# The pairwise chunk products of an RWKV-7 mixer with stationary and moving operands swapped, one bank for each product

**Profile.** The page is one execution under the profiler, slowest core; times in us unless marked ns, Lnnn a source line. Parts: engine busy times, 40 slices in busy tenths (PEclk is TensorE's granted clock), DMA queues, the critical chain, the costliest instruction groups (busy, mean ns, idle before and its releaser), DMA issues. The chain is left out here.

```text
span 2945.6 us, 42487 instructions
## 1 busy us (share of the span) xinstructions
PE 2810.8 (95%) x16610; PEld 2359.1 (80%) x16610; DVE 1609.1 (55%) x2432; ACT 1058.8 (36%) x1793; POOL 614.3 (21%) x494
## 2 busy tenths in 40 slices
PE   8989999999999999999999999999898998999998
PEld 6769876878888766757788888976787898999986
DVE  5865556365543464934533337965344456566643
ACT  4354343432222323252423224544344233422223
POOL 2430110121100221440100003344355000121101
PEclk9989899999999999989999999998899999999999
DMA  4200221122232312202232222210000122222221
GB/s 156 88 8 8 94 93 58 58 86 94 94 99 95 110 65 66 93 8 86 87 96 98 94 93 73 87 37 1 6 2 1 44 93 72 79 95 93 94 93 65
DMA packets 60307, 210.62 MB, mean 72 GB/s; under 512 B 7926, under 2 KB 8566, under 8 KB 59990
## 3 DMA queue, kind: packets, MB, share of 16 engines
q1 hardware_dynamic: 58934, 207.39, 21.3%
q10 hardware_dynamic: 1184, 0.59, 0.1%
HBM read 205.84 MB, written 2.10 MB: 71 GB/s over the span
## 5 line engine op out<-in xcount | busy, mean ns | idle before, releaser
L272 PE MATMUL ps<-normed_hi,slab_hi 128*128 128x264 f32 (+2 forms) x2568 | 869.5, 339 | 27.7 <-DVE normed_lo L576 13.4
L274 PE MATMUL ps<-normed_hi,slab_lo 128*128 128x264 f32 (+2 forms) x2568 | 853.2, 332 | 0.0
L273 PE MATMUL ps<-normed_lo,slab_hi 128*128 128x264 f32 (+2 forms) x2568 | 852.2, 332 | 0.0
L153 ACT ACTIVATE slab_hi<-ring 128x1024 fp32r<-128x1024 f32 x376 | 397.2, 1057 | 967.4 <-PE ps L274 954.5
L157 DVE TENSOR_TENSOR slab_lo<-ring,slab_hi 128x1024 fp32r<-128x1024 f32 x360 | 481.4, 1339 | 385.3 <-ACT slab_hi L153 384.8
L272 PEld LDWEIGHTS ps<-normed_hi,slab_hi 128*128 128x128 f32 x2568 | 487.1, 190 | 96.2 <-issue 34.9
L273 PEld LDWEIGHTS ps<-normed_lo,slab_hi 128*128 128x128 f32 x2568 | 487.2, 190 | 52.4 <-issue 4.3
L274 PEld LDWEIGHTS ps<-normed_hi,slab_lo 128*128 128x128 f32 x2568 | 485.7, 189 | 49.3
L272 PE MATMUL ps<-hidden_hi,slab_hi 128*128 128x512 f32 x560 | 220.8, 394 | 5.6 <-DVE hidden_lo L223 5.6
L274 PE MATMUL ps<-hidden_hi,slab_lo 128*128 128x512 f32 x560 | 222.7, 398 | 0.0
L273 PE MATMUL ps<-hidden_lo,slab_hi 128*128 128x512 f32 x560 | 221.4, 395 | 0.0
(11 more groups left out here) (573 smaller groups left out, 3999.1 us busy)
## 6 DMA issues: line engine op xcount, KB each, us to landing
ring<-in_stream SPq DMA_DIRECT2D x376, 512.0 KB, 3.3
h<-in_x SPq DMA_DIRECT2D x8, 256.0 KB, 5.8
mix_y<-in_sgu_b SPq DMA_DIRECT2D x1, 1024.0 KB
out_features<-ffn_hidden SPq DMA_DIRECT2D x2, 512.0 KB, 3.2
xn<-in_c_recip_count SPq DMA_DIRECT2D x1, 512.0 KB, 3.5
rwkv_a<-in_mem SPq DMA_DIRECT2D x1, 512.0 KB, 4.1
rwkv_b<-in_mem SPq DMA_DIRECT2D x1, 512.0 KB, 5.1
sgu_ln<-in_sgu_ln SPq DMA_DIRECT2D x1, 512.0 KB
```

The source lines that it names most:

```text
L153: self.nc.scalar.activation(self.hi[:, n % PARTS, :], self.ring[:, n % SLOTS, :], ACT.Copy).then_inc(self.hi_ready, 1)
L272: nc.tensor.matmul(to, lhsT[0], rhs[0], start=start, stop=False)
L273: nc.tensor.matmul(to, lhsT[0], rhs[1], start=False, stop=False)
L274: return nc.tensor.matmul(to, lhsT[1], rhs[0], start=False, stop=stop)
```

**Starting point.**

| what | value |
|---|---|
| median of 3 launches | 2946.93 us (2944.77 to 2949.73) |
| the profiled execution | 2946.93 us, span 2945.6 us |
| TensorE matmul busy | 2810.8 us (95%) |
| TensorE weight load busy | 2359.1 us (80%) |
| VectorE busy | 1609.1 us (55%) |
| ScalarE busy | 1058.8 us (36%) |
| mean granted TensorE clock | 0.970 |

**Task.**

```python
def wkv7_scan(r, decay, k, v, a_vec, b_vec):
    def step(s, inp):
        r_t, w_t, k_t, v_t, a_t, b_t = inp
        sa = jnp.einsum('bhvk,bhk->bhv', s, a_t)
        s = (s * w_t[:, :, None, :] + sa[..., None] * b_t[:, :, None, :]
             + v_t[..., None] * k_t[:, :, None, :])
        y = jnp.einsum('bhvk,bhk->bhv', s, r_t)
        return s, y
    ...

# in rwkv7_mixer
    y = wkv7_scan(r, decay, k, v, -kk, kk * a)
```

**Change tried.** The block-diagonal tile becomes the stationary operand (128 columns) and the token vectors of one chunk the moving one (64 columns). The two heads of a pair then land in the two halves of the partitions, and a product fills one bank, so four products of a pair have a bank each and only the fifth reuses one. The r blocks are replaced by k blocks. The loop over pairs moves outside the loop over products on TensorE and VectorE; the first product and its mask are in another order. `akT` holds one pair instead of two, and the second pair's masking into it waits for the first pair's products with v (`w_filled`). VectorE adds the identity and makes the first `amask` of a pair right after that pair's products.

```diff
-        a_blocks, b_blocks, r_blocks = prod, amask, inv
-        akT = K.buf(local, "rwkv_akT", [P, PAIRS, 2, NCH, CH])[CH:P]
+        a_blocks, b_blocks, k_blocks = prod, amask, inv
+        akT = K.buf(local, "rwkv_akT", [P, 2, NCH, CH])[CH:P]
...
-        def mask(n):
-            return masks_in[0:CH, n * CH:(n + 1) * CH].unsqueeze(1).to_broadcast((CH, NCH, CH))
+        def mask(n, o):
+            return masks_in[half[o], n * CH:(n + 1) * CH].unsqueeze(1).to_broadcast((CH, NCH, CH))
...
-        products = ((b_t, a_blocks, a_ready), (k_t, a_blocks, a_ready), (a_t, b_blocks, b_ready), (b_t, r_blocks, r_ready), (k_t, r_blocks, r_ready))
-
-        def pair(q, n):
-            return two_banks(q, 2 * (n % 2))[0:CH]
+        products = ((a_blocks, b_t, a_ready), (b_blocks, a_t, b_ready), (k_blocks, a_t, k_ready), (b_blocks, r_t, b_ready), (k_blocks, r_t, k_ready))
...
             def _(pe):
                 warm(K, 0, 4)
-                for n, (tokens, heads, ready) in enumerate(products):
-                    for q in range(PAIRS):
+                for q in range(PAIRS):
+                    for n, (lhs, rhs, ready) in enumerate(products):
                         pe.wait_ge(ready, 2 * (q + 1))
-                        if n >= 2:
-                            pe.wait_ge(drained[q], 2 * (n - 1))
+                        if n == 4:
+                            pe.wait_ge(drained[q], 2)
                         for c in range(NCH):
-                            last = nc.tensor.matmul(pair(q, n)[:, c, :], tokens[:, q, c * CH:(c + 1) * CH], heads[:, q, c, :], start=True, stop=True)
+                            last = nc.tensor.matmul(bank(q, n % 4)[:, c, :], lhs[:, q, c, :], rhs[:, q, c * CH:(c + 1) * CH], start=True, stop=True)
                         last.then_inc(filled[q], 1)
                 for q in range(PAIRS):
 
-                    pe.wait_ge(drained[q], 10)
+                    pe.wait_ge(drained[q], 8)
                     for o in range(2):
                         h = 2 * q + o
                         for c in range(NCH):
-                            last = nc.tensor.matmul(bank(q, 1 + 2 * o)[0:CH, c, :], akT[:, q, o, c, :], v_tok[:, c, h * HD:(h + 1) * HD], start=True, stop=True)
+                            last = nc.tensor.matmul(bank(q, 1 + 2 * o)[0:CH, c, :], akT[:, o, c, :], v_tok[:, c, h * HD:(h + 1) * HD], start=True, stop=True)
                         last.then_inc(w_filled[q], 1)
-                for q in range(PAIRS):
                     pe.wait_ge(firstT[q], 1)
+                    pe.wait_ge(drained[q], 10)
                     pe.wait_ge(w_out[q], 2)
...
             def _(dve):
...
-                for n, m in enumerate((3, 1, 0, 2, 2)):
-                    for q in range(PAIRS):
+                for q in range(PAIRS):
+
+                    for n, m in enumerate((0, 3, 1, 2, 2)):
                         dve.wait_ge(filled[q], n + 1)
+                        if n == 2 and q:
+
+                            dve.wait_ge(w_filled[q - 1], 2)
                         for o in range(2):
-                            to = (blocks(invT, q, o), akT[:, q, o], blocks(amat, q, o), rb[:, 2 * q + o], rk[:, 2 * q + o])[n]
-                            nc.vector.tensor_tensor(to, pair(q, n)[:, :, half[o]], mask(m), ALU.mult).then_inc(drained[q], 1)
-                for q in range(PAIRS):
+                            to = (blocks(amat, q, o), blocks(invT, q, o), akT[:, o], rb[:, 2 * q + o], rk[:, 2 * q + o])[n]
+                            nc.vector.tensor_tensor(to, bank(q, n % 4)[half[o]], mask(m, o), ALU.mult).then_inc(drained[q], 1)
                     dve.wait_ge(drained[q], 10)
                     nc.vector.tensor_tensor(invT[:, q], invT[:, q], K.ident.unsqueeze(1).to_broadcast((P, NCH, P)), ALU.add).then_inc(firstT[q], 1)
...
             def _(act):
-                for to, src, ready, zero, count in ((a_blocks, a_t, a_ready, zeroed, 1), (b_blocks, b_t, b_ready, zeroed_too, 1), (r_blocks, r_t, r_ready, zeroed, 2)):
+                for to, src, ready, zero, count in ((a_blocks, a_t, a_ready, zeroed, 1), (b_blocks, b_t, b_ready, zeroed_too, 1), (k_blocks, k_t, k_ready, zeroed, 2)):
```

More of the change, by code:

```diff
@@ L1436, in rwkv_chunk_stage @@
         inv, invT, amask = (K.buf(local, n, [P, PAIRS, NCH, P]) for n in ("rwkv_inv", "rwkv_invT", "rwkv_A_level"))
-        a_blocks, b_blocks, r_blocks = prod, amask, inv
-        akT = K.buf(local, "rwkv_akT", [P, PAIRS, 2, NCH, CH])[CH:P]
+        a_blocks, b_blocks, k_blocks = prod, amask, inv
+        akT = K.buf(local, "rwkv_akT", [P, 2, NCH, CH])[CH:P]
         low = [amat[0:CH, q].rearrange("p c i -> p (c i)").rearrange("p (o c i) -> p o c i", o=2, c=NCH) for q in range(PAIRS)]
-        arrived, zeroed, zeroed_too, chain, a_ready, b_ready, r_ready = (K.sem(n) for n in (
-            "masks_arrived", "blocks_zeroed", "A_zeroed", "chunk_chain", "a_blocks_ready", "b_blocks_ready", "r_blocks_ready"))
+        arrived, zeroed, zeroed_too, chain, a_ready, b_ready, k_ready = (K.sem(n) for n in (
+            "masks_arrived", "blocks_zeroed", "A_zeroed", "chunk_chain", "a_blocks_ready", "b_blocks_ready", "k_blocks_ready"))
         filled, drained, w_filled, w_out, firstT, masked, turned, inv_out, z_filled, z_out, d_filled, d_added, x_filled = (
@@ L1481, in _ @@
                 nc.gpsimd.memset(a_blocks, 0.0).then_inc(zeroed, 1)
-                nc.gpsimd.memset(r_blocks[:], 0.0).then_inc(zeroed, 1)
+                nc.gpsimd.memset(k_blocks[:], 0.0).then_inc(zeroed, 1)
                 nc.gpsimd.memset(invT[:], 0.0).then_inc(zeroed, 1)
```

**Outcome.** New time over old: 1.0068, so slower.

| | before | changed |
|---|---|---|
| median | 2945.79 us (17 runs, 2943.31 to 2951.97) | 2967.48 us (17 runs, 2950.17 to 2970.95) |
| ratio | 1 | 1.0068 (95% interval 1.0059 to 1.0079) |
| profiled execution, span | 2945.6 us | 2966.3 us |
| PE busy | 2810.8 us | 2829.5 us |
| mean granted clock | 0.970 | 0.963 |

The changed kernel is 0.68% slower; the medians are 21.7 us apart. Of all 39 executions of it on record three are so short (2952.95 us is the third).

A forecast was written before the change was run, and what follows sets the result against it. TensorE was taken to bound the stage, serial between its barriers. Products ending 2.3 us later and the shared akT move the first transposes by 4.7 us: 2946.9 + 4.7 = 2951.6 us, range 2947.5 to 2956.5.

The forecast's parts named there:

- half the moving columns bring nothing: Pairwise products: 128 stationary columns come every 115 ns even with one moving column; 116 taken, ten groups 18.6 instead of 17.4 us.
- the waits for the copied blocks: First pair's products: TensorE waits for its b blocks, +0.4 us, and for its k blocks, +0.7 us.
- the sum: Stage up to the first transposes: products end 2.3 us later, then the akT wait; transposes +4.7 us in all.
- one way to a slower end: Idle TensorE, nearly 3 then 1 us, lets clock fall to 0.50: 2954 to 2957 us; slower by over 0.2%, 0.39.
- The cost of the shared akT: Second pair's a-k masking waits for first pair's products with v, near 249.4; drained near 252.2, transposes near 255.2 us.

**Why the prediction was wrong.**

The prediction was 2951.6 us with a range to 2956.5; 2967.48 was measured, 21.7 us above the 2945.79 of before. The main cause of the loss is the clock of TensorE during the pairwise products: it was granted at 0.50 instead of 1.00 from about 232 us of the span until 276 us, so that the ten product groups (five products for each of two pairs) took 32.2 us instead of 17.6. It takes two things at once, both brought by the change. The stream of 64 moving columns alone, without waits, kept the full clock through the products (2945.27 us, ratio to before 0.9998). Much the same waits and the same pair order under a stream of 128 moving columns kept it too (2953.77 us in the old orientation, 2953.6 us in the new one with columns computed twice). The changed kernel with nothing but its two short waits of 0.34 and 0.61 us taken away, by another order of ScalarE's copies, took 2951.85 us.

Point by point:

- That half the moving columns bring nothing was right on the pace. The prediction put 116 ns on a record of the swapped matmuls and 18.6 us on ten groups, 1.2 more than it counted for before. At full clock a group takes 1.79 us from start to start in the kernel without waits for copies, 112 ns a record, against 109 before; ten groups without waits took 17.9 us, 0.3 more than before. The 64 moving columns do not set the rate, since 128 of them under the same weight loads came at the same pace. The Trainium skill, page "TensorE: Matmul & The Clock Gate", section "LDWEIGHTS (loading the stationary operand)", says that the time of a weight load goes by its columns and not by its rows. The traces agree in direction: at full clock a load of 128 rows took 137 ns with 64 columns and 192 ns with 128, and one of 64 rows and 64 columns 135 ns.
- The step that failed is the next one: that the same pace means the same clock. The prediction priced the waits for the copied blocks at their own length, 0.4 and 0.7 us (measured 0.34 and 0.61), put nothing on the clock in the products, and asked about it only where TensorE would idle for nearly 3 us for akT, near 249 to 252 us. The fall came some 17 us earlier, at the short waits, and only where the stream around them moved 64 columns for every load of 128. It then stayed: 27 us of back-to-back narrow matmuls, with TensorE counted busy all the time, did not bring the clock back; it returned only after 128-column matmuls had run. So the products took 14.6 us more than before, where the sum had 2.3.
- The prediction named one way to a slower end: the idle time for akT lets the clock fall to 0.50, and work worth 2 to 5 us runs at half. That is the right effect in the wrong place and at a fraction of its price. The work that did run at half clock was nearly the whole of the products, 17.6 us at full clock.
- The cost of the shared akT was seen: the second pair's masking waited for the first pair's products with v, and TensorE idled 3.10 us before the second ones, where the sum had 2.8. What was missed is that the clock is down behind the products even where they keep it: in the kernel without waits for copies, the way from the first product with v to the transposes took 255.30 - 245.72 = 9.6 us, against 7.8 in the prediction and 5.2 before. The second products with v took 3.64 us there, the first 2.07. The long idle time is not needed for that: with an akT for each pair and 128 moving columns a wait of 0.88 us was followed by the same fall.
- One slip of 0.2 us in the sum has no weight: the prediction ends the products at 247.4 us, counting 17.4 us for the ten groups before, where the trace has 17.6.
- That the kernel without waits for copies took 2951.85 us, so near to the predicted 2951.6, is partly luck: it has no waits for copies, which were in the sum, and has the fall behind the products, which was not.

How often the clock falls depends on something that differs between executions of one kernel. Two of 17 runs of the changed kernel escaped, by their mean clock, and with one wait of 0.87 us put into the swapped stream five of ten did. What differs is open. The same page of the Trainium skill, in its Part 1, "The HAM clock gate", says of the start of a kernel that the number of matmuls before the clock rises varies from run to run with the phase of the activity monitor. Here it is a fall in mid-kernel that varies, and no trace here shows a phase.

**What to carry to other kernels.**

When the weight load sets the rate, do not judge a stream of matmuls by its pace and busy share alone: with half as many moving columns it looks equally busy, but short waits that a stream of 128 moving columns got through here halved the clock in 15 of 17 executions, and the narrow stream did not win it back. Keep such a stream free of waits, here by copying operands in the order in which the consumer takes them (ScalarE's copies by pair, some 15 us), or move more columns per load (14 us here). When a change alters an operand's shape and the order of work at once, time each of them alone: here the swap alone cost nothing measurable, the rest alone 8 us, and both together 21.7.

**What the runs showed of the hardware that was not expected.**

- More columns computed, less time: with 128 moving columns instead of 64 under the same 128-column weight loads the changed kernel went from 2967.48 to 2953.6 us.
- A wait of 0.34 and one of 0.61 us that ended 2.6 us apart were enough for the narrow stream, while waits of 0.18, 0.65 and 1.68 us in a stream of 128 moving columns left the clock at 1.00.
- A single wait of 0.87 us gave a two-valued time, 2945 to 2947 or 2962 to 2966 us, half of the runs each: a median between two such values describes no execution, and the mean granted clock beside each run (0.970 to 0.972 or 0.962 to 0.964) tells them apart.
- The same narrow stream held either level: 1.00 for 17.9 us in the kernel with the swap alone, and 0.50 for 27 us in the changed kernel, busy all the time in both.
- Behind the products with v, the fall did not go by the width of the stream alone: in the kernel before, a wait of 1.23 us left it at 1.00; after narrow products a wait of 1.36 us, and after wide ones a wait of 0.88 us, was followed by 0.50. What decides there was not isolated.
